# A hybrid four-branch layer on eight cores: convolution's norm sums, the normed own tokens and the own squares stand elsewhere in the order of work

**Profiler page.** How to read it: one execution, slowest core, us unless ns; L and a number is a source line. 1 busy time by engine, 2 the same in 40 slices (tenths; PEclk the granted TensorE clock), 3 DMA queues, 4 the chain that set the end, 5 groups by cost and what they waited for, 6 DMA issues and landing times.

```text
span 448.9 us, 9040 instructions; the slowest of 8 cores (444.2 to 448.9 us)
## 1 busy us (share of the span) xinstructions
PE 431.3 (96%) x3681; PEld 425.2 (95%) x3681; DVE 190.3 (42%) x588; ACT 126.7 (28%) x304; POOL 77.2 (17%) x82
## 2 busy tenths in 40 slices
PE   7979999999999999999999999999599999999994
PEld 7979999999999999999999999999599999999994
DVE  5995536322941611423675254258640143111213
ACT  2844226132311311311632141212452231000132
POOL 0597600002213003003000300003100000111321
PEclk9997999999999999999999999999799999999998
DMA  7996523343452434335224322533008689999941
GB/s 202 327 326 232 174 55 123 99 156 105 95 187 96 134 124 129 133 100 183 84 91 129 126 92 93 192 118 88 30 16 267 196 266 314 271 296 295 290 138 48
DMA packets 22928, 72.05 MB, mean 161 GB/s; under 512 B 3784, under 2 KB 5320, under 8 KB 22888
## 3 DMA queue, kind: packets, MB, share of 16 engines
q1 hardware_dynamic: 22120, 70.13, 49.8%
q0 software_dynamic: 480, 1.19, 0.8%
q10 hardware_dynamic: 288, 0.17, 0.1%
HBM read 69.74 MB, written 1.73 MB: 159 GB/s over the span
## 4 chain that ended last, share of the span: by engine, by line
PE 86%; DVE 9%; DMA 2%; issue 1%; ACT 1%; DVEq 0%; SPq 0%; ACTq 0%
PE u_bank L794 47%; PE t_bank L809 10%; PE t_bank L815 10%; PE t_bank L812 10%; PE x_bank L849 7%; DMA x_own<-in_xown 2%; DVE p_lo L1254 2%; PE x_bank L942 1%; DVE k_st L1334 1%; DVE hf L1268 1%; DVE w_lo L1221 1%; DVE w_sc L1230 1%; DVE rope_tmp L1325 1%; DVE rt L1604 0%; PE x_bank L869 0%
## 5 line engine op out<-in xcount | busy, mean ns | idle before, releaser
L794 PE MATMUL u_bank<-hf,w_raw 128*128 128x132 f32 (+2 forms) x1472 | 183.1, 279 | 3.6 <-DVEq L1215 3.6
L794 PEld LDWEIGHTS u_bank<-hf,w_raw 128*128 128x128 f32 x1472 | 175.8, 190 | 4.8 <-issue 4.7
L812 PE MATMUL t_bank<-w_lo,p_hi 128*128 128x256 f32 x448 | 117.2, 279 | 0.0
L812 PEld LDWEIGHTS t_bank<-w_lo,p_hi 128*128 128x128 f32 x448 | 81.7, 190 | 0.0
L809 PE MATMUL t_bank<-w_hi,p_hi 128*128 128x256 f32 (+1 forms) x280 | 75.0, 297 | 0.0
L815 PE MATMUL t_bank<-w_hi,p_lo 128*128 128x256 f32 (+1 forms) x280 | 71.1, 282 | 0.0
L809 PEld LDWEIGHTS t_bank<-w_hi,p_hi 128*128 128x128 f32 x280 | 51.3, 196 | 0.3 <-issue 0.2
L678 POOL TENSOR_TENSOR w_sc<-w_raw,ng 128x1024 f32<-128x1024 f32 x14 | 28.8, 2089 | 125.3 <-PE t_bank L815 74.3
L815 PEld LDWEIGHTS t_bank<-w_hi,p_lo 128*128 128x128 f32 x280 | 50.2, 191 | 0.1
L809 PE MATMUL t_bank<-w_hi_packed,p_hi 128*128 128x256 f32 x168 | 48.5, 289 | 0.0
L815 PE MATMUL t_bank<-w_hi_packed,p_lo 128*128 128x256 f32 x168 | 46.6, 277 | 0.0
(11 more groups left out here) (299 smaller groups left out, 457.2 us busy)
## 6 DMA issues: line engine op xcount, KB each, us to landing
w_raw<-in_wa SPq DMA_DIRECT2D x63, 512.0 KB, 3.6
w_raw<-in_wg SPq DMA_DIRECT2D x32, 512.0 KB, 5.8
w_raw<-in_wb SPq DMA_DIRECT2D x16, 512.0 KB, 5.3
w_raw<-in_wo SPq DMA_DIRECT2D x8, 512.0 KB, 5.6
p_raw<-in_xp SPq DMA_DIRECT2D x7, 512.0 KB, 15.8
x_own<-in_xown SPq DMA_DIRECT2D x2, 326.0 KB, 5.8
x_res<-in_xown SPq DMA_DIRECT2D x1, 528.0 KB, 5.8
s_smp<-in_st SPq DMA_DIRECT2D x1, 516.0 KB
```

The lines of the kernel that those rows point to most:

```text
L794: mm = pe.matmul(u_bank[u % BANKS][:, 0:w], w_raw[:, slot, sub * blocks + k], x, start=(k == 0), stop=(k == blocks - 1))
L812: pe.matmul(out[:, 0:2 * P], p_hi[:, j, k], lo[:, k], start=False, stop=False)
```

**Starting point.**

| | before |
|---|---|
| time, median of 2 runs | 453.32 us |
| profiled execution, its own time | 450.65 us |
| its span (slowest core, core 2) | 448.9 us |
| spans of cores 0 to 7 | 445.0, 445.1, 448.9, 448.0, 444.2, 444.8, 444.8, 444.2 us |
| granted TensorE clock, cores 0 to 7 | 0.989, 0.989, 0.981, 0.985, 0.988, 0.989, 0.989, 0.988 |
| TensorE (PE) busy, core 2 | 431.3 us (96%) |
| VectorE (DVE) busy | 190.3 us (42%) |
| ScalarE (ACT) busy | 126.7 us (28%) |
| GpSimd (POOL) busy | 77.2 us (17%) |

**Task.**

```python
def hybrid_layer(x, pos, buf_a, s_ret, buf_c, c_ml, n_ml, m_ml, norm_g, w_in, ...):
    h = rmsnorm(x, norm_g)
    p = jnp.einsum('btd,dn->btn', h, w_in)
    (a_b, a_c, a_u, a_z, r_q, r_k, r_v, r_z, c_glu, c_z,
     m_q, m_k, m_v, m_o, m_z, m_i, m_f, g_all) = jnp.split(p, _split_points(), axis=-1)
...
    conv_a, new_buf_a = causal_dwconv(a_c * a_u, buf_a, conv_a_w)
    o_a = jax.nn.silu(a_z) * (a_b * conv_a)
...
    ret, new_s_ret = retention_chunked(rq, rk, heads(r_v, RET_HEADS), s_ret)
    o_r = jax.nn.silu(r_z) * head_norm(ret, ret_gn_g).astype(dt)
    glu_v, glu_g = jnp.split(c_glu, 2, axis=-1)
    conv_c, new_buf_c = causal_dwconv(glu_v * jax.nn.sigmoid(glu_g), buf_c, conv_c_w)
    o_c = jax.nn.silu(c_z) * jax.nn.silu(layernorm(conv_c + conv_c_b, ln_c_g, ln_c_b))
...
    hm, new_c, new_n, new_m = mlstm_chunked(m_q, m_k, m_v, i_pre, f_pre, c_ml, n_ml, m_ml)
    o_m = jax.nn.silu(m_z) * head_norm(jax.nn.sigmoid(m_o) * hm, ml_gn_g).astype(dt)
    branches = jnp.stack([o_a, o_r, o_c, o_m], axis=2)
    proj = jnp.einsum('btnw,nwd->btnd', branches, w_br)
    gates = jax.nn.sigmoid(g_all.reshape(bsz, T, N_BRANCH, D_MODEL))
    y = jnp.einsum('btd,de->bte', jnp.sum(gates * proj, axis=2), w_out)
    return x + y, states
```

**Patch.** Four things move. Convolution's steps add1, ln1, add2, ln2, ln3 and xres, which stood in the pops of the first tiles of pair 7 (ln2 in the same pop as the transposes "back" of the mLSTM branch), now begin with the twelfth pop of that pair, so that ln1 and all behind it stand after its tiles; the first entry of mLSTM's attention stands one pop later. Step h, which norms the own tokens, stands ahead of the low parts of the fifth prior tile and of the raw unit behind it. The own squares' sum is cut in two: four matmuls ahead of the first tile, four behind it, and ScalarE's root, VectorE's reciprocal and the first two raw units follow behind that tile. At the start, the own tokens are loaded in two halves one right behind the other, and the first weights in one transfer behind them; the split of the gate weights (wi) stands ahead of the two scale steps. At the end, y is multiplied and stored in two parts instead of three.

```diff
--- before.py
+++ after.py
@@ -55,7 +55,7 @@
 PRODS = 4
 WARM = 17
 HALVES = (slice(0, KD // 2), slice(KD // 2, KD))
-Y_PARTS = (slice(0, 4), slice(4, 6), slice(6, 8))
+Y_PARTS = (slice(0, 4), slice(4, 8))
 BRANCHES = (0, 3, 2, 1)
 GATE_ORDER = [n * KD + j for n in BRANCHES for j in range(KD)]
 
@@ -137,7 +137,7 @@
 
     def attention(g):
 
-        a = [[("w",)]] if g == "m" else []
+        a = [[], [("w",)]] if g == "m" else []
         a += [[("at", g, x)] for x in ("kt", "vt", "kts", "vts", "sc", "scs")]
         b = [[]] + [[("at", g, x, i)] for i in (0, 2) for x in ("num", "nums")] + [[]]
         norms = [("pre", g, x) for x in (("den", "gate", "stat", "aggr") if g == "m" else ("stat", "aggr"))]
@@ -154,17 +154,20 @@
     def own_kv(p, i):
         unit(PAIRS[p][0] + "kv"[i], PAIRS[p][1], pair_items[p][i])
 
-    plan.extend([("hx",), ("xsq",), ("scale", 0), ("scale", 1), ("wi",)])
+    plan.extend([("hx",), ("xsq",), ("wi",), ("scale", 0), ("scale", 1)])
     pair_split(0)
     own_kv(0, 0)
-    plan.extend([("xp", 0), ("rms",)])
     own_kv(0, 1)
-    plan.extend([("raw", 0), ("raw", 1), ("xp", 1)])
+    plan.extend([("xp", 0), ("rms0",), ("xp", 1)])
     for p in range(len(PAIRS)):
         for j in range(PT):
             plan.append(("tile", p, j))
             if p != 1 or j > 1:
                 plan.append(("evac", p, j))
+            if (p, j) == (0, 0):
+                plan.extend([("rms",), ("raw", 0), ("raw", 1)])
+            if (p, j) == (0, 2):
+                plan.append(("h",))
             if p == 0:
                 if j + 2 < PT:
                     plan.append(("xp", j + 2))
@@ -177,8 +180,6 @@
                 elif j < 3:
                     own_kv(1, j - 1)
                     plan.append(("raw", j + 1))
-                    if j == 2:
-                        plan.append(("h",))
                 elif j < PT - 1:
                     own_unit()
                 if j == 4:
@@ -201,8 +202,9 @@
                 if p == LAST_PAIR["m"]:
                     attn_q.extend(attention("m")[0])
                 elif p == len(PAIRS) - 1:
-                    conv_q.extend([[], [("turn", "k"), ("add1",)], [], [], [("ln1",)], [], [("add2",)], [], [("ln2",)], [], [], [("ln3",)],
-                                   [("xres",)]])
+                    conv_q.extend([[], [("turn", "k")]] + [[]] * 9)
+                    conv_q.extend([[("add1",)], [], [], [("ln1",)], [], [], [("add2",)], [], [], [], [("ln2",)], [], [],
+                                   [("ln3",)], [("xres",)]])
             if PAIRS[p][0] == "m" and j == 1:
                 plan.append(("ncol", p))
             if j == 2 and p + 1 < len(PAIRS):
@@ -300,7 +302,7 @@
              "norm": 1, "ln1": 1, "ln2": 1, "ln3": 1, "rtok": 1, "ysq": 1, "finish": 1}
 DVE_PARTS = {"turn": 1, "hx": 2, "wi": 1, "rms": 1, "h": 1, "xp": 1, "ift": 1, "g1": 2, "g2": 1, "g3": 1, "g4": 1, "g5": 1, "w": 1,
              "rtok": 1, "ext": 1, "pre": 1, "norm2": 1, "ln1": 1, "ln2": 1, "ln3": 1,
-             "a_out": 1, "ncol": 1, "vscale": 1, "finish": 3}
+             "a_out": 1, "ncol": 1, "vscale": 1, "finish": 2}
 
 
 def act_parts(step):
@@ -321,7 +323,7 @@
     a = d = x = 0
     act, dve, xn, users, prev = {}, {}, {}, {}, {}
     for s in PLAN:
-        if s[0] in ("load", "unit", "raw", "scale", "split", "tile", "evac", "add1", "add2"):
+        if s[0] in ("load", "unit", "raw", "scale", "split", "tile", "evac", "add1", "add2", "rms0"):
             continue
         act[s], dve[s] = a, d
         a, d = a + act_parts(s), d + dve_parts(s)
@@ -510,7 +512,7 @@
         gain_set, rope_in, gate_in, hist_in = sem("gain_set"), sem("rope_in"), sem("gate_in"), sem("hist_in")
         tables_in = sem("tables_in")
         xres_in = sem("xres_in")
-        ready, ones_set, first_half = sem("ready"), sem("ones_set"), sem("first_half")
+        ready, ones_set = sem("ready"), sem("ones_set")
         scaled_by_pool, scaled_by_dve = sem("scaled_by_pool"), sem("scaled_by_dve")
         pool_own, squares_added = sem("pool_own"), sem("squares_added")
         prior_high = sem("prior_high")
@@ -620,12 +622,9 @@
             def whole(dst, src, landed):
                 sp.dma_start(dst[tuple(slice(None) for _ in dst.shape)], src).then_inc(landed, 16)
 
-            (_, n), slot = ITEMS[fresh[0]]
             for i, ks in enumerate(HALVES):
                 sp.dma_start(x_own[:, ks], xown[:, ks]).then_inc(x_in[i], 16)
-                cs = slice(4 * P * i, 4 * P * i + 4 * P)
-                sp.dma_start(w_raw[:, slot, ks].rearrange("p k c -> p (k c)"),
-                             wa[n][:, cs]).then_inc((first_half, w_in[slot])[i], 16)
+            load(fresh[0])
             load(fresh[1])
             prior(0)
             prior(1)
@@ -655,10 +654,9 @@
                     sp.wait_ge(hist_out, 32)
                     sp.dma_start(x_res[:, :, :], xown[:, :, own]).then_inc(xres_in, 16)
 
-            for i in (0, 2):
-                dve_did(sp, ("finish",), i + 1)
-                sp.dma_start(y[:, Y_PARTS[i]], yt[:, Y_PARTS[i]]).then_inc(y_out, 16)
-            sp.wait_ge(y_out, 48)
+            dve_did(sp, ("finish",))
+            sp.dma_start(y[:, Y_PARTS[0]], yt[:, Y_PARTS[0]]).then_inc(y_out, 16)
+            sp.wait_ge(y_out, 32)
 
         @block.gpsimd
         def _(pool):
@@ -771,8 +769,7 @@
                 if u >= BANKS:
 
                     drained(pe, u - BANKS)
-                if u:
-                    pe.wait_ge(w_in[slot], 16 * USE[it])
+                pe.wait_ge(w_in[slot], 16 * USE[it])
                 if kind == "br":
                     once(("o", i[0]), dve_did, o_last[i[0]])
                 elif (kind, i) in RAW_OWN:
@@ -789,7 +786,6 @@
                     else:
                         if u == 0 and k in (0, KD // 2):
                             dve_did(pe, ("hx",), 2 if k else 1)
-                            pe.wait_ge(*((w_in[slot], 16) if k else (first_half, 16)))
                         x = (hx if (kind, i) in RAW_OWN else hf)[:, k, TW - w:TW]
                     mm = pe.matmul(u_bank[u % BANKS][:, 0:w], w_raw[:, slot, sub * blocks + k], x, start=(k == 0),
                                    stop=(k == blocks - 1))
@@ -855,11 +851,15 @@
                     mm = small(xb(s)[:, j:j + 1], p_sum[:, j], ones[:, 0:1])
                 mm.then_inc(x_pe, 1)
 
-            def rms(s):
+            def rms0(s):
                 act_did(pe, ("xsq",))
                 pe.wait_ge(ready, 1)
-                for k in range(KD):
-                    mm = small(xb(s)[:, 0:TW], ones[:, :], x_sq[:, k], k == 0, k == KD - 1)
+                for k in range(KD // 2):
+                    small(xb(("rms",))[:, 0:TW], ones[:, :], x_sq[:, k], k == 0, False)
+
+            def rms(s):
+                for k in range(KD // 2, KD):
+                    mm = small(xb(s)[:, 0:TW], ones[:, :], x_sq[:, k], False, k == KD - 1)
                 mm.then_inc(x_pe, 1)
 
             def ifo(s):
@@ -995,7 +995,7 @@
             pe.wait_ge(ones_set, 1)
             for i in range(WARM):
                 small(x_bank[1][:, 0:P], ones[:, :], ones[:, :])
-            walk({"unit": unit, "tile": tile, "rms": rms, "rtok": rtok_, "ifo": ifo, "ift": ift, "g2": g2, "g3": g3, "g4": g4,
+            walk({"unit": unit, "tile": tile, "rms0": rms0, "rms": rms, "rtok": rtok_, "ifo": ifo, "ift": ift, "g2": g2, "g3": g3, "g4": g4,
                   "w": w, "state": state, "at": attend, "ln1": ln1, "ln2": ln2, "ysum": ysum})
 
         @block.scalar
@@ -1224,8 +1224,6 @@
             def scale(s):
                 i = s[1]
                 slot = ITEMS[PAIR_ITEMS[0][i]][1]
-                if i == 0:
-                    dve.wait_ge(first_half, 16)
                 dve.wait_ge(w_in[slot], 16)
                 TT(w_sc[0][:, :, half(i)], w_raw[:, slot], ng[:, :].unsqueeze(2).to_broadcast([P, KD, P]),
                    ALU.mult).then_inc(scaled_by_dve, 1)
```

**Outcome.** Change in run time: -2.1%.

The changed kernel takes 439.81 us (median of 11 executions), against 450.26 us for the kernel before in the same comparison (median of 10, among whose high ones are the two known ahead of the change, 453.12 and 453.51 us). The ratio is 0.9788 with a 95% interval of 0.9738 to 0.9838: 2.1% faster, and since the interval reaches to 1.6% it stays open whether the gain is over 2%.

The account below looks back on a forecast made before the run. TensorE, 96% busy, was taken to bound the kernel, so its idles and the clock after them count. Gains of 7.0 - 0.5 + 5.7 - 0.2 = 12.0 us gave 441.3 us; stated 441.5 us, range 438.0 to 445.5.

Parts of the forecast that it names:

- the stall in the last pair of prior tiles: Pair 7, behind the mLSTM transposes: 4.6 us idle plus 2.35 us of lower clock, 7.0 us gained on every core.
- new waits among the gate units: TensorE's small norm-sum matmuls, moved between the gate units, find free banks; 0.5 us allowed for new waits.
- The reason given for the stall: Pair 7: VectorE reads out x_bank late, having waited 1.76 us for ScalarE's abz, which stood behind the convolution's square.
- The second stall: First unit on hf (normed own tokens), core 2: 3.57 us idle, then a slow clock costing some 2.6 us more.
- The mis-sized term: Opening: hf there at about 31 us; core 2 gains 5.7 us, the quicker cores only 1.5 us.
- The danger named: Start: TensorE idles over 2 us for whole first weights; if its clock falls, 2 to 4 us return; within 2%: 0.27.
- the end: Last store of y, larger by half: 0.2 us lost.

**Why the forecast held, and which of its terms were off.**

**The main cause is shown.** The kernel before loses the most where the layer norm of the convolution module stands among the last short tiles. The largest part of the gain, 6.6 to 6.7 us on every core, is the stall in the last pair of prior tiles. There TensorE stood idle for 4.63 us at a PSUM bank that VectorE had not read out, and then ran its next matmuls at half clock. With the convolution's norm steps alone moved behind those tiles, the median span of the cores fell from 444.6 to 437.9 us; with these steps alone put back into the changed kernel it was 443.9 us, against 437.3 us with them moved. The forecast priced this part at 4.6 us of idle and 2.35 us of half clock, 7.0 us; the two runs give 6.7 and 6.6 us. The runs move all of convolution's late steps together, from the first addition to the last load, so they do not tell how much each is worth. Half a microsecond had been set aside for new waits among the gate units. There were none: the clock and the busy share are full in that whole stretch.

**The reason given for the stall was right but was one link of several.** The forecast blamed the 1.76 us in which VectorE waited for ScalarE, held up by the convolution's square. With the norm's first step alone put one place later that wait vanished, but the square then held up the next read-out of a tile, and TensorE's wait only fell from 4.6 to 3.5 us. With its second step and what follows put two places later, TensorE waited up to 2.65 us for stored keys instead, and 1.0 and 1.5 us in new places (the first because the norm's matmul had taken the bank between two transposes), and the time did not move (ratio 1.0003). These runs fit a gap that is filled by the sum of the norm's work on ScalarE and VectorE between short tiles: moving one step helped little or not at all, and moving all of it did.

**The second stall: right that it goes, wrong on why it was long.** This is TensorE's wait for the normed own tokens, near 32 us. The forecast took 3.6 us of idle and 2.6 us of half clock on core 2 as a matter of VectorE's order of work. The order explains 1.5 us, which all cores had. The rest was a collision: on late cores (those that ended over 2.5 us behind the others) GpSimd's scaling of the next weights began just ahead of VectorE's multiplication that norms the tokens, which then took 3.17 us instead of 1.60 us; TensorE's idle grew to 3.57 us, its clock fell, and the core ended 4 us behind. With only GpSimd's scaling made to wait, no execution of six had a late core, against 9 of 12 of the unchanged kernel beside it. Since the slowest of eight cores sets the time, this is worth some 3 us: the unchanged kernel took 446.5 to 447.3 us when no core was late and 449.6 to 453.1 us when one or more were. In the profile of the changed kernel the collision is absent on all eight cores: GpSimd is still busy with the squares when the normed tokens are written (its scaling starts at 33.8 us on core 4, two microseconds behind the end of that multiplication). One of its eight compared executions, 441.69 us, still had a core 2.8 us behind the others, and there the cause stays open.

**The mis-sized term is the opening.** The forecast expected the normed tokens at about 31 us, a gain of 1.5 us on the quick cores and of 5.7 us on core 2. They were ready at 31.9 us and the quick cores gained 0.1 us there. On core 2 TensorE started on them at 32.05 instead of 34.16 us and kept its clock, which makes 2.1 + 2.6 = 4.7 us. The step that norms the tokens, moved alone, gave 1.5 us (median span 444.5 to 443.0 us) and let TensorE start on the normed tokens at 30.71 us. The other changes of the opening gave most of it back. The timeline of VectorE in the changed kernel shows where:

```profile
14.97 1.23 DVE L1252 TENSOR_TENSOR p_lo<-p_raw,p_hi 128x1024 fp32r<-128x1024 f32 x1 [1.47 <-ACTq L1007]
...
17.11 1.22 DVE L1252 TENSOR_TENSOR p_lo<-p_raw,p_hi 128x1024 fp32r<-128x1024 f32 x1 [0.91 <-ACTq L1007]
...
19.44 1.29 DVE L1332 TENSOR_TENSOR k_st<-k_st,rope_tmp 128x128 f32<-128x128 f32 x1
...
22.36 1.88 DVE L1252 TENSOR_TENSOR p_lo<-p_raw,p_hi 128x1024 fp32r<-128x1024 f32 x1
...
30.35 1.50 DVE L1266 TENSOR_TENSOR hf<-hx,rbc 128x1296 f32<-128x1296 f32 x1
```

VectorE finished splitting the weights 2 us sooner (13.5 instead of 15.6 us) and then stood 1.47 + 0.91 = 2.4 us waiting for ScalarE. The chain of waits names what held ScalarE up at first, the load of the first prior tile:

```profile
2.60 10.26 DMA p_raw<-in_xp
...
12.89 1.06 ACT p_hi L1022
13.95 0.96 ACT p_sq L1026
```

A head start on VectorE was counted in full, though the next input on its way landed only at 12.86 us. The rest was lost in VectorE instructions that took longer beside GpSimd's squares (pairs of them begun at 19.28 and 21.88 us): storing a tile's keys took 1.29 us and the third split of tokens 1.88 us, where the kernel with only the norm step moved needed 0.61 and 1.21 us. From the first split to the norming of the own tokens it took 15.4 us here and 13.3 us there; the second wait and these two longer instructions, 0.9 + 1.35 us, fill the difference. That GpSimd is the cause of the longer ones is read from the overlap and was not tested. Which of the other changes (the loads in another order, the gate weights' split ahead of the scaling, the own squares summed around the first tile) costs how much was not tried.

**The danger named did occur and cost little.** The forecast feared that TensorE's clock would fall while it waits for the whole first weights. In the changed kernel's profile these waits lasted 1.1 to 2.1 us and the clock stayed at 1.00. In one core of the changed kernel with the norm steps put back, TensorE waited 2.92 us for its first weights, and its clock fell to 0.50, the lower of its two levels (1.2 GHz). The first 32 matmuls ended 2.65 us later than on core 4 of the changed kernel (1.0 us from the later start, 1.7 us from the clock), of which 0.24 us was left when the normed tokens were first used, since waits stood in between anyway.

**The sum.** The forecast was 441.5 us, in a range of 438.0 to 445.5 us, with over 2% as the likeliest gain; measured were 439.8 us and 2.1%, in an interval of 1.6 to 2.6%. 12.0 us were forecast from 453.3 us, and 10.45 us measured from 450.26 us: the two executions known beforehand were both as high as the ones with late cores. The starting point was 3.1 us too high and the gain 1.5 us too large, and that these errors partly cancel in the time (441.3 us summed up, 439.8 us measured) is luck. The gain is made of 6.7 us in the last pair and about 3 us from late cores gone. The opening gave 0.1 us on a quick core, and the end cost 0.2 us, as forecast: from the end of TensorE's last matmul to the end of the span it is 5.66 us before and 5.85 us after. These two add next to nothing. A further 0.5 us, not forecast, came from a wait at the entry of mLSTM's attention that went with the later entry. The parts add up to 10.1 us. The ratio stands for less, about 9.5 us, since four of the eight executions before that it compares took 446.8 to 447.3 us, as those without a late core do.

**What to carry to other kernels.**

When an engine waits at a shared bank, look at all the work of the engines that free the bank in the stretch ahead of it: taking one step away can move the wait to the next consumer, as in two of these runs, and moving the whole chain to where the bottleneck engine has long, independent work removed it here. Compare the cores of one profile with each other before explaining a stall, since a stall that only some cores have can come from a collision in time and not from the order of work. A head start of one engine is worth no more than the arrival of its next input allows.

**What the runs showed of the hardware.**

- VectorE's multiplication of 128 x 1296 fp32 elements with both inputs in SBUF took 1.49 to 1.61 us on nearly all cores, 2.04 us on two cores beside GpSimd's sum of squares, and 2.76 and 3.17 us where GpSimd's multiplication of 128 x 1024 elements had begun ahead of it; GpSimd's pair of these then took 6.00 and 5.01 us instead of 3.80 us.
- TensorE's clock after an idle: ahead of the first units, idles of 1.15 to 2.21 us left it at 1.00, and so did 2.44 and 2.61 us, while 2.29 and 2.92 us were followed by 0.50. Later in the kernels 2.18, 3.57 and 4.63 us were each followed by 0.50. Eight cores that idled 2.62 to 2.65 us at the same place of one execution went both ways, six to 0.50 and two not. So in these traces the length of an idle did not by itself decide. The Trainium skill, TensorE: Matmul & The Clock Gate, section "What's actually happening", says that the throttled state is the default and activity releases it; with 0.50 after many of these idles and 1.00 once the matmuls had run on for some microseconds, the traces agree.
- An idle can cost more than itself: behind the 4.63 us the clock stayed at 0.50 for another 4.7 us of matmuls, and moving the steps that caused it gave back 6.7 us.
